# A limit of five gathers under way in an expert lookup of 512 indirect DMAs

## The edit

Before it issues a gather, GpSimd waits until the gather five places back in its order has landed. For u(n, s) that is v(n-1, s-3), for v(n, s) it is u(n+1, s-2); the first eight gathers are all of u.

```diff
             def u_rows(n, s, first=False):
-                if not first:
+                if first:
+                    if s >= 5:
+                        pool.wait_ge(u_landed[s - 5], 16)
+                else:
+                    landed_back(v_landed, (n - 1) * GROUP + s - 3)
                     pool.wait_ge(u_free, (n - 1) * GROUP + s + 1)
                 i = n * GROUP + s
                 gather(urow[:, s, :], peer_u[0], ids[:, i:i + 1], u_landed[s])
 
+            def landed_back(landed, back):
+
+                if back >= 0:
+                    pool.wait_ge(landed[back % GROUP], 16 * (back // GROUP + 1))
+
             def v_rows(n, s):
+                if n + 1 < NG:
+                    landed_back(u_landed, (n + 1) * GROUP + s - 2)
                 if n > 0:
                     pool.wait_ge(v_free, (n - 1) * GROUP + s + 1)
```

## The computation

```python
def peer(h, wq, subkeys, u_tab, v_tab):
    ...   # ids (T, 128) and gates (T, 128) from two rounds of top_k
    def block(args):
        xb, ib, gb = args
        ub = jnp.take(u_tab, ib, axis=0)
        a = jnp.einsum('td,ted->te', xb, ub, preferred_element_type=jnp.float32)
        w = gb * jax.nn.gelu(a, approximate=False)
        vb = jnp.take(v_tab, ib, axis=0)
        return jnp.einsum('te,ted->td', w.astype(vb.dtype), vb)
```

## Baseline

| | before |
|---|---|
| median of 3 runs | 1240.74 us |
| the profiled execution: time, span | 1236.13 us, 1234.3 us |
| PE / DVE / ACT / POOL busy | 85% / 51% / 22% / 43% |
| q0, the gathers' queue | 276.39 MB, 57.4% of 16 engines' span |
| u gathers, v gathers, issue to landing (median) | 12.6 us, 12.6 us |
| chain that ended last: PE, DMA | 47%, 26% |
| of it DMA for u rows, for v rows | 19%, 4% |

### One profiled run, no edit

How to read it: one execution, slowest core, us unless ns; L and a number is a source line. 1 busy time by engine, 2 the same in 40 slices (tenths; PEclk the granted TensorE clock), 3 DMA queues, 4 the chain that set the end, 5 groups by cost and what they waited for, 6 DMA issues and landing times.

```text
span 1234.3 us, 11459 instructions
## 1 busy us (share of the span) xinstructions
PE 1051.7 (85%) x3339; PEld 561.4 (45%) x3339; DVE 635.1 (51%) x1463; ACT 271.4 (22%) x741; POOL 535.1 (43%) x589
## 2 busy tenths in 40 slices
PE   2999999799868787878877878787889999999988
PEld 2857764785323232323333323232336545474553
DVE  6434664475776575674775766744441152202430
ACT  3003231212212121121133211210112443116230
POOL 1400000146777777777777777777750012000100
PEclk9999999999998989999988898989899999999999
DMA  9994651769999999999999999999997344023300
GB/s 344 321 337 158 251 204 44 221 225 357 388 410 410 409 410 409 410 410 410 410 409 410 409 409 409 410 410 409 410 390 258 136 160 139 24 108 116 136 0 34
DMA packets 121593, 361.69 MB, mean 293 GB/s; under 512 B 13416, under 2 KB 16240, under 8 KB 121424
## 3 DMA queue, kind: packets, MB, share of 16 engines
q0 software_dynamic: 76000, 276.39, 57.4%
q1 hardware_dynamic: 42768, 82.97, 18.9%
q10 hardware_dynamic: 2784, 1.88, 0.5%
HBM read 360.15 MB, written 1.05 MB: 293 GB/s over the span
## 4 chain that ended last, share of the span: by engine, by line
PE 47%; DMA 26%; issue 8%; POOL 6%; DVE 6%; ACT 6%; SPq 0%; POOLq 0%; DVEq 0%; ACTq 0%
DMA wring<-in_peer_u,ids 19%; PE bank L1128 13%; PE bank L1319 12%; PE bank L1138 8%; POOL wring L710 6%; DMA wring<-in_peer_v,ids 4%; PE bank L1119 4%; DMA wring<-in_ada_w 3%; DVE wring L1801 2%; PE bank L1185 2%; PE bank L1199 1%; PE bank L1166 1%; PE bank L1222 1%; ACT hT L920 1%; DVE modb L1530 1%
## 5 line engine op out<-in xcount | busy, mean ns | idle before, releaser
L1319 PE MATMUL bank<-wring,hT 128*128 128x512 f32 x1024 | 512.7, 654 | 126.1 <-ACT hT L920 103.2
L1801 DVE CUSTOM_DVE_ANT_0 wring<-wring,bank 128x1024 f32<-128x1024 f32 x256 | 312.3, 1220 | 228.9 <-DMA wring<-in_peer_u,ids 227.7
L1319 PEld LDWEIGHTS bank<-wring,hT 128*128 128x128 f32 x1024 | 205.4, 208 | 433.3 <-issue 298.4
L710 POOL DMA_INDIRECT wring<-in_peer_u,ids x256 | 245.0, 957 | 111.1 <-issue 90.0
L710 POOL DMA_INDIRECT wring<-in_peer_v,ids x256 | 242.4, 947 | 98.9 <-issue 63.4
L1128 PE MATMUL bank<-wring,hT 128*128 128x512 f32 (+1 forms) x448 | 195.2, 593 | 0.0
L742 POOL TENSOR_SCALAR small<-small 128x2 f32<-128x2 f32 (+3 forms) x16 | 3.1, 193 | 378.6 <-ACTq L801 219.2
L1128 PEld LDWEIGHTS bank<-wring,hT 128*128 128x128 f32 x448 | 85.2, 192 | 102.0 <-issue 102.0
L920 ACT ACTIVATE hT<-const,small 128x128 f32<-128x128 f32 x256 | 78.3, 388 | 150.9 <-DVE small L1806 150.9
L1138 PE MATMUL bank<-hT,wring 128*128 128x256 f32 x448 | 101.7, 388 | 0.9 <-DVE hT L1580 0.9
L1138 PEld LDWEIGHTS bank<-hT,wring 128*128 128x128 f32 x448 | 86.1, 194 | 15.3 <-issue 3.6
(11 more groups left out here) (250 smaller groups left out, 862.1 us busy)
## 6 DMA issues: line engine op xcount, KB each, us to landing
wring<-in_w_in SPq DMA_DIRECT2D x14, 2048.0 KB, 9.9
wring<-in_ada_w SPq DMA_DIRECT2D x8, 2048.0 KB, 14.1
wring<-in_w_out SPq DMA_DIRECT2D x6, 2048.0 KB, 10.9
wring<-in_ada_w SPq DMA_DIRECT2D x8, 1024.0 KB, 16.3
wring<-in_peer_wq SPq DMA_DIRECT2D x4, 2048.0 KB, 12.0
wring<-in_peer_u,ids POOLq DMA_INDIRECT x256, 12.6
wring<-in_peer_v,ids POOLq DMA_INDIRECT x256, 12.6
wring<-in_w_in SPq DMA_DIRECT2D x2, 1792.0 KB, 13.6
```

What stands on the lines that cost most here:

```text
L710: pool.indirect_dma_start(dst, None, table, bass.IndirectOffsetOnAxis(index, 0)).then_inc(landed, 16)
L1319: last = pe.matmul(pb[half][:, :], diag[:, b * GROUP + s, :], vgat[:, s, half * 512:(half + 1) * 512], start=False, stop=False, skip_group ...
L1801: dve.tensor_tensor_reduce(urow[:, s, :], urow[:, s, :], h_psum(t), 1.0, 0.0, ALU.mult, ALU.add, a8[:, b, s:s + 1]).then_inc(u_free, 1)
```

## Measured

Slower: a run takes 2.4% more time than it did.

With the limit the kernel took 1275.4 us (median of 10 runs, 1263.03 to 1285.82) against 1239.77 us (10 runs, 1237.75 to 1252.67): a ratio of 1.0245, 95% interval 1.0196 to 1.0293. It is slower. Two of the ten runs with the limit, 1283.3 and 1285.82 us, fell in a slower state of the chip and are left out of the ratio. The profiled execution took 1271.84 us, its span was 1270.0 us.

A forecast was written before the change was run, and what follows sets the result against it. The prediction took the DMA engines to bound the stage from about 260 to 930 us, so the limit could not shorten it. It expected some 4 us of loss from a lower rate: 1245 us, between 1237 and 1270.

The forecast's parts named there:

- no change: Whole kernel: time within 0.5% of before, with 1245 us predicted; chance 0.50.
- What bounds the stage: Gather stage, about 260 to 930 us: DMA engines always busy at 409 GB/s, 512 gathers costing about 656 us.
- GpSimd's waits for buffers: Gather stage: GpSimd's waits for PE and DVE on buffers should mostly vanish, but they cost nothing now.
- the reserve: Gather stage: five gathers hold 6.4 us of transfer against a 5.1 us round, leaving only about one gather spare.
- The case that the prediction set against its own: Gather stage: uneven landings run engines dry; 393 GB/s, 26 us more, kernel 1267 us; slower by over 0.5%: 0.43.
- a stretch of the kernel before: First stretch of the gather stage, at 393 GB/s; at that rate the gathers would take 682 us.
- the forecast's own sum: Gather stage: 404 instead of 409 GB/s throughout would cost 8 us; part of this expected, some 4 us.
- a short stretch of the kernel before: Gather stage at 330 to 340 us: 404 GB/s was moved when landing took about 6 us.

## Review

### Why the prediction was wrong

It forecast 1245 us, within 1237 to 1270, with "no change" the likeliest; 1275.4 us was measured.

**What bounds the stage: right.** The 512 gathers are bound by the DMA engines at 408 to 409 GB/s, 1.28 us per gather, and the limit removes nothing from that. The landing time fell from 12.6 to 5.8 us, and nothing was gained by it. GpSimd's waits for buffers nearly vanished, as forecast (from some 20 gathers to one), and were worth nothing either way: with PE multiplying only half the columns of each v row, so that the v buffers come free earlier, the gathers took 713.4 us against 707.9 us with the limit alone.

**The main cause.** With five under way the issue of each gather hangs on the landing of an earlier one, and this round is longer than the transfers in it. A gather starts 0.82 us after the landing it waits for (421 of 507 do so), and lands 5.85 us later: 6.67 us per round, 1.33 us per gather, where five gathers give the DMA engines only 6.4 us of work. The engines run short, the rate falls from 408 to 384 GB/s (320 to 920 us), and the gathers take 37.3 us longer (670.6 us before, 707.9 us after). That depth is the cause is shown by changing it alone: with four under way the kernel took 1422.83 us, with six 1247.99 us, with eight 1240.6 us, the time of the kernel without a limit within 0.5%, with just as many waits.

**The step that failed** is the reserve. The prediction took the first gather of the stage, which meets empty queues, for the round: 4.8 us, plus 0.3 us for GpSimd, 5.1 us, and called 6.4 - 5.1 = 1.3 us a reserve of one gather. For a gather with little beside it the 5.1 us were right, by luck: with two under way a gather lands in 4.27 us, 0.5 us less than the 4.8 us, and from a landing to the next issue 0.82 us pass, 0.5 us more than the 0.3 us. But that is not the time of one among five. With three under way a landing took 5.09 us, with four 5.69 us, although four hold only 5.1 us of transfer in a round of 6.5 us, so that the engines were far from full (318 of 408 GB/s). A landing is that of the last of 16 engines; the first and the last are 0.69 us apart with two under way and 1.34 to 1.58 us with three to five. While the last one finishes, the gate holds back the next gather, also from engines that are done. This lag is less than half of the growth from 4.27 us with two to 5.85 us with five; the first landing comes later too (3.58 and 4.51 us after issue), and why it does stays open. And GpSimd, which issues one at a time every 1.24 us, gains 0.04 us per gather on engines that need 1.28 us: by these two numbers a lead of one gather, once lost, takes an estimated 30 issues to rebuild.

**The case that the prediction set against its own came true, and was priced too low.** It named engines that run dry while GpSimd waits for the last of 16 landings as the way to a slower kernel, with 26 us and 1267 us, at the 393 GB/s of a stretch of the kernel before. The stage came out at 384 GB/s. In the forecast's own sum only 4 us were entered for a lower rate, because a short stretch of the kernel before had moved 404 GB/s while landings took 6 us. That stretch had no gate: GpSimd did not wait for landings there and issued every 1.24 us. A rate read from an open queue was carried over to a closed round.

**Where the 37 us lie.** In the kernel with the limit the 511 times from one issue to the next add up to 43.9 us more than 511 times 1.285 us; in the kernel before to 6.6 us more. The difference is the 37.3 us. Of the 43.9 us, 24.5 us are at gathers issued right after a landing, 9.5 us at four stalls, and 9.9 us at single gathers. The four stalls, at gathers 113, 211, 309 and 407, each starting a gather 3.22 us instead of 0.82 us after its landing, stand in all the kernels with the added waits, from two to eight under way. With six under way they are about what is left of the loss (0.80%), with eight they cost nothing measurable. The limit exposes them rather than makes them. At these gathers 3.2 us pass from GpSimd's wait to the start (0.8 us at most others), and in the kernel without the limit 3.1 us pass at gather 505, again 98 on; at the four themselves it had got through its wait 4.4 to 8.2 us ahead, so that such a delay was covered. Why every 98th gather takes longer from wait to start was not settled: neither a landing nor a buffer is late there.

### What to carry to other kernels

A limit on transfers under way is paid for where the round from issue to landing to next issue is longer than the transfer time of as many gathers; take the round from gathers among others, not from the first one on empty queues. Here five gathers, 6.4 us of transfer against a round of 6.67 us, cost 2.45%, and the sixth (7.7 us against 7.56 us) brought the engines back to 409 GB/s between four stalls. Where an issuer is hardly faster than the engines it feeds (1.24 against 1.28 us), what a wait loses is hardly made up, so a queue that grows by itself is a reserve rather than waste.

### What the runs showed of the hardware

- From the landing that ends a wait to the start of the indirect DMA on GpSimd 0.82 us pass, at every depth (median over the gathers, from two to six under way).
- With one other under way, a gather of 128 rows of 4 KB lands 4.2 us after the start of its issue, 3.3 us after the issue's 0.94 us. The Trainium skill, "DMA: Bandwidth & Descriptors", section "Anatomy of one DMA — SWDGE (gpsimd) path", gives 2.0 us plus the bytes at 436 GB/s, by which 0.524 MB would take an estimated 3.2 us. Counted from the end of the issue the trace agrees; counted from its start the gather takes 1.0 us longer.
- Left alone, the 16 engines drift apart: in the kernel without a limit the first and the last landing of a gather were 1.6 us apart (median of the first 32 gathers) and 5.2 us at the end (last 128), while the rate stayed at 409 to 410 GB/s from about 340 us on. With the gate on whole landings the last 128 gathers showed 1.2 us with five under way and 3.2 us with eight.
- The DMA busy share hides part of the shortfall. With five under way it read 0.99 at 384 GB/s, with four 0.90 at 318 GB/s. 2.3% of the 4 KB packets took over 250 ns with five (0.5% before, 6.5% with four), against a usual 160 ns, and they count as busy. The bytes per second are the column to read.
